# Differential attention with both score maps in one Q and one K tile, 64 rows each, and the ALiBi bias taken out of the contraction

## The chip, the cores and the metric

The kernel runs on the 8 cores of one Trainium2 chip, one batch element on each core, with no exchange between them. The metric is the time on the device of the slowest core, in microseconds (us). TensorE (PE) multiplies matrices and loads their weights (PEld), VectorE is DVE, ScalarE is ACT, GpSimd is POOL and SyncE is SP. SP and POOL also issue the DMAs.

## What is computed

A decoder block: a SwiGLU feed-forward part, then retention and differential attention side by side on the same input, a gated merge of the two, a second feed-forward part and a norm. D = 1024, 2048 tokens for each core, 8 attention heads with two score maps (m = 0, 1) of head dimension 64 and values of 128. What the change touches is this:

```python
s = jnp.einsum('bhmqd,bhmkd->bhmqk', qb, k) * scale + bias[None, :, None]   # bias = -slope_h * (qpos - kpos)
s = jnp.where(dist >= 0, s, -jnp.inf)
p = jax.nn.softmax(s, axis=-1)
a = p[:, :, 0] - lam * p[:, :, 1]
return jnp.einsum('bhqk,bhkd->bhqd', a, v)
```

The slope of head h is 2 to the power -(h+1). Each head's output then goes through an RMS norm over its 128 values.

## The kernel before, in words

The program is written out by hand for each engine, and the order of work on an engine is the order in which its functions issue it. Semaphores join the engines. The stages follow one another: setup, feed-forward 1, retention, attention, merge, feed-forward 2, output.

**Attention, by units.** `UNITS` lists the 40 pairs of a query block qb (512 queries, 4 of them) and a key tile kt (128 keys, 4*qb+4 of them) of one head. 24 units are full (512 columns); the 16 on the diagonal have 512, 384, 256 and 128 columns. Unit g of the whole stage (8 heads of 40) goes through these steps:

- `pe_diff_scores`: scores of both maps, keys on the partitions and queries along the columns, into two PSUM banks (two pairs of banks, by turns). It waits for exp g-2 (`d_exp`), which frees the banks. On the diagonal each map gets a causal mask of 128 columns, added by a matmul of `umask` with the identity (line 1229).
- `act_diff`: one exp over both banks into `d_P` (line 1282).
- `pe_diff_pv`, two units behind (`LAG`): up to 8 matmuls of 129 columns, the 129th column being the sum of the softmax (line 1243). They gather in three banks, `acc`. The first unit of a query block waits until `d_oall` of the block before has been read out of them.

**The bias in the contraction.** A map's `d_Q` and `d_K` tiles hold its 64 rows of q or k and 6 rows (`c_qx`, `c_kx`) whose products add up to the bias. Map 0 uses partitions 0 to 69. Map 1 has its data on partitions 64 to 127 and the 6 rows on 0 to 5, with zeros between, and uses all 128. So there are two Q and two K tiles for a head, and two sets of them (`qkv_set`), by turns. `sp_diff_ali` loads the 6 rows of a later head by 4 small DMAs.

**Projections.** While head h runs, PE also computes q, k and v of head h+1: 12 groups, each after the scores of a unit in `PROJ_AT` = 2, 6, 9, 12, 14, 17, 20, 23, 26, 29, 32, 35. A group is 8 matmuls of 512 columns (line 1202, eight groups) or 32 of 128 columns (line 1206, four groups), all into bank 7. The next group waits until DVE has copied the last one out (`dve_diff_evac`, lines 1292 to 1299, semaphore `d_ev`). The 12 groups of head 0 run at the end of retention, in two banks by turns, three for each retention step. Head 7 has no groups beside it.

**Epilogue** of a query block, on DVE: `dve_diff_epi1` (reciprocal and `d_oall`, which frees the accumulators) as soon as its last values are in, then, in a later step of the loop, `dve_diff_epi2`: `d_o`, squares, sum, `d_vr`, a wait for a power on POOL (`d_rms`, line 1141), and four scalings into `d_n` (line 1332). SP then transposes `d_n` by DMA.

Of the kernel before, what the change touches and what calls it, by code (L numbers as in the profile page):

```python
# [1176 lines left out]
def pe_bank7(pe, s, use):  # L1177

    k = B7.index(use) - 1
    if k >= 0:  # L1180
        pe.wait_ge(s.d_ev, 12 * B7[k][1] + B7[k][2] + 1)


def pe_diff_proj(pe, t, s, h, i):
# [3 lines left out]
    if i == 0:  # L1188
        pe.wait_ge(s.wB[kb % 2], landed(B_PARTS, kb))
    if h == 0:  # L1190
# [4 lines left out]
        bank = t.ps[i % 2]  # L1195
    else:
        pe_bank7(pe, s, ("g", h, i))
        bank = t.ps[7]
    if i < 8:
        w = wk if i % 2 else wq  # L1200
        for kc in range(KC):
            m = pe.matmul(bank[:, :], lhsT=w[:, kc, :], rhs=t.hT[:, kc, tsl(i // 2)], start=kc == 0, stop=kc == KC - 1)  # L1202
    else:
        for j in range(4):
            for kc in range(KC):
                m = pe.matmul(bank[:, j * 128:(j + 1) * 128], lhsT=t.hT[:, kc, tsl((i - 8) * 4 + j, 128)],  # L1206
                              rhs=wv[:, kc, :], start=kc == 0, stop=kc == KC - 1)
    m.then_inc(s.d_pj, 1)
# [783 lines left out]
```

## Time and profile before

| | us |
|---|---|
| runs shown | 2535.08, 2614.03, 2851.15 (median 2614.03) |
| span of the profiled execution, slowest core (core 3) | 2536.8 |
| spans of all 8 cores | 2526.4 to 2536.8 |
| attention, core 3: first scores 1089.2, last values about 1577.7 | 488 |
| PE busy over the span | 2313.2 (91%) |
| DVE, ACT, POOL busy over the span | 1229.4, 853.5, 268.1 |

Times in the rows are us from the start of the span. A PE row's own time runs to the modelled end of its last matmul, so the pace of a stream is read from the starts of the rows that follow each other. "Idle before" is the time an engine sat idle just before the instruction, and the name behind the arrow is what it waited for.

### The profile page before, as it was taken

Reading aid. Unit: us, or ns where it says so; the run is one execution under the profiler, and the core shown is the slowest. Engines: PE = TensorE matmul, PEld = TensorE weight load, DVE = VectorE, ACT = ScalarE, POOL = GpSimd, SP = SyncE. Lnnn points to the kernel's source line nnn. Section 1 sums busy time; section 2 is a strip of 40 time slices with the busy share of each in tenths; the row PEclk is TensorE's granted clock in tenths of the full one; section 3 lists DMA queues with packets and bytes.
Section 4 is the critical chain, followed back from the end, with each engine's and each line's share of the span. In section 5 each row is a group of like instructions: output and inputs, shape, how many; then the busy total and the mean of one; then the engine's idle time right before and its main releaser. Section 6 shows DMA issues by size and latency. Waiting matters only on the chain.

```text
span 2536.8 us, 43368 instructions; the slowest of 8 cores (2526.4 to 2536.8 us)
## 1 busy us (share of the span) xinstructions
PE 2313.2 (91%) x15216; PEld 1311.4 (52%) x15216; DVE 1229.4 (48%) x2276; ACT 853.5 (34%) x1327; POOL 268.1 (11%) x284
## 2 busy tenths in 40 slices
PE   6779999998999999878899998899997789999986
PEld 3333444443444444456666666688885334444433
DVE  1424424428466656755555554455556243444255
ACT  3420011025455555355555556111124311101122
POOL 1000000012011111111111101000013100000021
PEclk9899999999999999989999999999998899999988
DMA  9636434551014402232332304875653023320002
GB/s 216 86 47 102 69 60 74 75 76 17 1 31 63 74 20 30 30 54 33 31 33 31 34 20 60 195 176 149 168 160 80 16 34 50 51 44 7 17 18 116
DMA packets 167920, 167.88 MB, mean 66 GB/s; under 512 B 47200, under 2 KB 146528, under 8 KB 163616
## 3 DMA queue, kind: packets, MB, share of 16 engines
q0 software_dynamic: 111136, 85.01, 25.5%
q1 hardware_dynamic: 56576, 80.09, 10.7%
q8 instruction: 131, 2.15, 0.3%
q14 instruction: 77, 0.63, 0.1%
HBM read 225.96 MB, written 19.92 MB: 97 GB/s over the span
## 4 chain that ended last, share of the span: by engine, by line
PE 79%; DVE 8%; issue 4%; ACT 3%; DMA 3%; POOL 2%; SPq 0%; DVEq 0%; ACTq 0%; POOLq 0%
PE psum L517 12%; PE psum L488 11%; PE psum L494 11%; PE psum L838 9%; PE psum L835 4%; PE psum L1243 4%; PE psum L1457 4%; PE psum L1445 4%; PE psum L1226 4%; PE psum L1202 3%; PE psum L1206 2%; PE psum L1435 2%; PE psum L1473 2%; PE psum L674 1%; DVE rstd L385 1%
## 5 line engine op out<-in xcount | busy, mean ns | idle before, releaser
L488 PE MATMUL psum<-hT,wA 128*128 128x512 bf16 x1408 | 345.0, 389 | 36.9 <-ACT sa L543 28.4
L553 DVE TENSOR_TENSOR actb<-psum,sa 128x512 bf16<-128x512 f32 x176 | 121.3, 692 | 508.5 <-PE psum L494 480.5
L1282 ACT ACTIVATE d_P<-psum 128x1024 bf16<-128x1024 f32 (+1 forms) x320 | 276.3, 896 | 209.3 <-PE psum L1226 120.6
L543 ACT ACTIVATE sa<-psum 128x512 bf16<-128x512 f32 x176 | 104.5, 597 | 701.6 <-PE psum L488 701.6
L494 PE MATMUL psum<-hT,wA 128*128 128x512 bf16 x1408 | 334.9, 381 | 0.0
L517 PE MATMUL psum<-actb,wB 128*128 128x512 bf16 x1408 | 327.4, 385 | 7.2 <-DVE actb L553 2.0
L562 DVE SCALAR_TENSOR_TENSOR xT<-psum,gatef,xT 128x512 f32<-128x512 f32 x320 | 234.5, 749 | 98.7 <-PE psum L517 77.3
L488 PEld LDWEIGHTS psum<-hT,wA 128*128 128x128 bf16 x1408 | 139.2, 100 | 210.7 <-issue 54.4
L517 PEld LDWEIGHTS psum<-actb,wB 128*128 128x128 bf16 x1408 | 135.5, 99 | 196.9 <-issue 55.8
L494 PEld LDWEIGHTS psum<-hT,wA 128*128 128x128 bf16 x1408 | 138.7, 99 | 169.6 <-issue 6.1
L1243 PE MATMUL psum<-d_V,d_P 128*128 128x129 bf16 x2176 | 183.3, 226 | 26.0 <-DVE d_oall L1311 25.9
L1226 PE MATMUL psum<-d_Q,d_K 70*128 70x512 bf16 (+7 forms) x640 | 186.6, 361 | 15.3 <-ACT d_P L1282 15.3
L1243 PEld LDWEIGHTS psum<-d_V,d_P 128*128 128x128 bf16 x2176 | 150.0, 101 | 82.9 <-issue 38.6
L1015 DVE SCALAR_TENSOR_TENSOR r_R<-r_R,psum 128x512 f32<-128x512 f32 x120 | 82.0, 683 | 122.2 <-PE psum L901 122.2
L1512 ACT ACTIVATE m_s<-psum 128x256 f32<-128x256 f32 x128 | 47.9, 385 | 265.8 <-PE psum L1445 265.7
L1202 PE MATMUL psum<-hT,wB 128*128 128x512 bf16 x512 | 123.3, 385 | 13.6 <-DVE d_K L1296 10.5
L838 PE MATMUL psum<-wA,hT 128*128 128x512 bf16 x512 | 121.5, 380 | 4.2 <-ACT r_v L919 4.2
L1457 PE MATMUL psum<-m_gin,wA 128*128 128x256 bf16 x1024 | 122.2, 273 | 3.1 <-DMA m_gin<-ret_sp 3.1
L835 PE MATMUL psum<-hT,wA 128*128 128x512 bf16 x512 | 120.9, 379 | 0.0
L1457 PEld LDWEIGHTS psum<-m_gin,wA 128*128 128x128 bf16 x1024 | 99.9, 98 | 15.4 <-issue 3.8
L1530 DVE SCALAR_TENSOR_TENSOR xT<-psum,gatef,xT 128x256 f32<-128x256 f32 x256 | 102.7, 476 | 0.1
L1546 DVE TENSOR_TENSOR m_t<-psum,m_s 128x256 f32<-128x256 f32 x64 | 27.1, 424 | 134.5 <-PE psum L1457 111.2
(145 smaller groups left out, 2906.7 us busy)
## 6 DMA issues: line engine op xcount, KB each, us to landing
m_gin<-ret_sp SPq DMA_DIRECT2D x32, 1024.0 KB, 5.9
wA<-w_ffn_in POOLq DMA_DIRECT2D x20, 1024.0 KB, 15.1
wC<-w_cond POOLq DMA_DIRECT2D x14, 1024.0 KB, 9.7
m_din<-diff_sp SPq DMA_DIRECT2D x32, 384.0 KB, 3.3
wB<-w_ffn_out POOLq DMA_DIRECT2D x10, 1024.0 KB, 9.0
xs<-x SPq DMA_DIRECT2D x16, 512.0 KB, 11.1
ret_sp<-r_gst SPq DMA_DIRECT2D x32, 256.0 KB, 2.9
out<-ost SPq DMA_DIRECT2D x16, 512.0 KB, 2.8
```

What stands on the lines that cost most here:

```text
L488: a = pe.matmul(pa[:, :], lhsT=wa[:, kc, ft * 128:(ft + 1) * 128], rhs=t.hT[:, kc, tsl(tb)], start=kc == 0, stop=kc == KC - 1)
L494: b = pe.matmul(pb[:, :], lhsT=wb[:, kc, ft * 128:(ft + 1) * 128], rhs=t.hT[:, kc, tsl(tb)], start=kc == 0, stop=kc == KC - 1)
L517: o = pe.matmul(po[:, :], lhsT=wo[:, ft, dc * 128:(dc + 1) * 128], rhs=t.actb[q % 2][:, ft, tsl(tb)], start=(q, ft) == terms[0], stop=(q, ...
L553: dve.tensor_tensor(out=t.actb[c % 2][:, ft, tsl(tb)], in0=t.ps[2 + n % 2][:, :], in1=t.sa[n % 2][:, :], op=ALU.mult).then_inc(s.f_act[i], 1)
L562: dve.scalar_tensor_tensor(out=t.xT[:, dc, tsl(tb)], in0=t.ps[OUT_BANK[m]][:, :], scalar=t.gatef[:, i * 8 + dc:i * 8 + dc + 1], in1=t.xT[: ...
L835: i = pe.matmul(r_bank(t, p)[:, :], lhsT=w[:, kc, cc * 128:(cc + 1) * 128], rhs=t.hT[:, kc, tsl(tb)], start=kc == 0, stop=kc == KC - 1)
L838: i = pe.matmul(r_bank(t, p)[:, :], lhsT=t.hT[:, kc, tok], rhs=(wv if part == 1 else wg)[:, kc, :], start=kc == 0, stop=kc == KC - 1)
L1202: m = pe.matmul(bank[:, :], lhsT=w[:, kc, :], rhs=t.hT[:, kc, tsl(i // 2)], start=kc == 0, stop=kc == KC - 1)
L1226: i = pe.matmul(bank[:, off:512], lhsT=t.d_K[qkv_set(h)][m][r, tsl(kt, 128)], rhs=t.d_Q[qkv_set(h)][m][r, qb * 512 + off:(qb + 1) * 512], ...
L1243: i = pe.matmul(acc(t, slot, 129), lhsT=t.d_P[g % 4][:, m, j * 128:(j + 1) * 128], rhs=t.d_V[qkv_set(h)][:, kt, 0:129], start=kt == 0 and ...
L1282: act.activation(out=t.d_P[g % 4][:, :, off:512], in_=t.psum[:, 1024 * (g % 2):1024 * (g % 2 + 1)].rearrange("p (m c) -> p m c", m=2)[:, : ...
L1457: i = pe.matmul(t.ps[4 * yc + 2][:, 0:TB], lhsT=wro[:, kc, ys], rhs=t.m_gin[k % 2][:, kc, :], start=kc == 0, stop=kc == 15)
```

## The change

Both maps of a head now share one `d_Q` and one `d_K` tile: map 0 on partitions 0 to 63, map 1 on 64 to 127. A score matmul therefore contracts over one half of the rows of the array, and the two maps stand on different halves (`half`). The bias has two forms:

- heads 0 to 2 (`N_EXT` = 3): the 6 bias rows stand in tiles of their own, `d_XQ` and `d_XK`, at partitions 0 and 64 with zeros between, and two more matmuls, again one on each half, add them;
- heads 3 to 7: a column of `d.abias`, chosen by kt - 4*qb, holds the key's part of the bias for each partition and is the `bias` operand of the exp. The query's part is the same for all keys of a softmax column, and is left to the division by the sum.

The masks of a diagonal unit now stand behind the scores of both maps. DVE copies a q or k group out with one instruction over 128 partitions where two over 64 stood. POOL clears `d_XQ` and `d_XK` (128 partitions) in place of the 64 rows that it cleared before. SP loads `abias` once in the setup and the bias rows for 3 heads only. The epilogue is cut in four functions, and projection groups can be cut in pieces (`PIECES`), but each group stands whole at the place it had. The tile memory is of the same size.

```diff
 def pe_diff_scores(pe, t, s, g):
@@
+    k = qkv_set(h)
+    banks = [t.ps[2 * (g % 2) + m] for m in range(2)]
+    half = [slice(0, 64), slice(64, 128)]
+    q, kk = slice(qb * 512 + off, (qb + 1) * 512), tsl(kt, 128)
     for m in range(2):
-        r = slice(0, 70) if m == 0 else slice(0, 128)
-        bank = t.ps[2 * (g % 2) + m]
-        i = pe.matmul(bank[:, off:512], lhsT=t.d_K[qkv_set(h)][m][r, tsl(kt, 128)],
-                      rhs=t.d_Q[qkv_set(h)][m][r, qb * 512 + off:(qb + 1) * 512], start=True, stop=j < 0)
-        if j >= 0:
-            i = pe.matmul(bank[:, off:off + 128], lhsT=t.idb[:, :], rhs=t.umask[:, :], start=False, stop=True)
+        i = pe.matmul(banks[m][:, off:512], lhsT=t.d_K[k][half[m], kk], rhs=t.d_Q[k][half[m], q], start=True,
+                      stop=j < 0 and h >= N_EXT)
+    if h < N_EXT:
+        for m in range(2):
+            i = pe.matmul(banks[m][:, off:512], lhsT=t.d_XK[k][half[m], kk], rhs=t.d_XQ[k][half[m], q], start=False,
+                          stop=j < 0)
+    if j >= 0:
+        for m in range(2):
+            i = pe.matmul(banks[m][:, off:off + 128], lhsT=t.idb[:, :], rhs=t.umask[:, :], start=False, stop=True)
     i.then_inc(s.d_sc, 1)
...
 def act_diff(act, t, s):
@@
+        if g == N_EXT * NU:
+            act.wait_ge(s.const, N_CONST)
+        col = 16 * (h - N_EXT) + kt - 4 * qb + 12
@@
-                       func=AF.Exp).then_inc(s.d_exp, 1)
+                       func=AF.Exp, bias=t.abias[:, col:col + 1] if h >= N_EXT else 0.0).then_inc(s.d_exp, 1)
...
 def dve_diff_evac(dve, t, s, h, i):
@@
     elif i % 2:
-        dve.tensor_copy(out=t.d_K[k][0][0:64, tsl(i // 2)], in_=bank[0:64, :])
-        dve.tensor_copy(out=t.d_K[k][1][64:128, tsl(i // 2)], in_=bank[64:128, :]).then_inc(s.d_ev, 1)
+        dve.tensor_copy(out=t.d_K[k][:, tsl(i // 2)], in_=bank[:, :]).then_inc(s.d_ev, 1)
     else:
-        dve.tensor_scalar(out=t.d_Q[k][0][0:64, tsl(i // 2)], in0=bank[0:64, :], scalar1=0.125, scalar2=None, op0=ALU.mult)
-        dve.tensor_scalar(out=t.d_Q[k][1][64:128, tsl(i // 2)], in0=bank[64:128, :], scalar1=0.125, scalar2=None,
+        dve.tensor_scalar(out=t.d_Q[k][:, tsl(i // 2)], in0=bank[:, :], scalar1=0.125, scalar2=None,
                           op0=ALU.mult).then_inc(s.d_ev, 1)
...
 def sp_diff_ali(sp, d, t, s, h):
@@
-    sp.dma_start(out=t.d_Q[k][0][64:70, :], in_=d.qx[h]).then_inc(s.d_ali[h % 2], 16)
-    sp.dma_start(out=t.d_K[k][0][64:70, :], in_=d.kx[h]).then_inc(s.d_ali[h % 2], 16)
-    sp.dma_start(out=t.d_Q[k][1][0:6, :], in_=d.qx[h]).then_inc(s.d_ali[h % 2], 16)
-    sp.dma_start(out=t.d_K[k][1][0:6, :], in_=d.kx[h]).then_inc(s.d_ali[h % 2], 16)
+    for m in range(2):
+        sp.dma_start(out=t.d_XQ[k][64 * m:64 * m + 6, :], in_=d.qx[h]).then_inc(s.d_ali[h % 2], 16)
+        sp.dma_start(out=t.d_XK[k][64 * m:64 * m + 6, :], in_=d.kx[h]).then_inc(s.d_ali[h % 2], 16)
...
 def pool_diff_clear(pool, t, s, k):
-    pool.memset(t.d_Q[k][1][0:64, :], 0.0).then_inc(s.d_z, 1)
-    pool.memset(t.d_K[k][1][0:64, :], 0.0).then_inc(s.d_z, 1)
+    pool.memset(t.d_XQ[k][:, :], 0.0).then_inc(s.d_z, 1)
+    pool.memset(t.d_XK[k][:, :], 0.0).then_inc(s.d_z, 1)
...
 def dve_diff(dve, t, s):
@@
-        if h < 7 and u in PROJ_AT:
-            dve_diff_evac(dve, t, s, h + 1, PROJ_AT.index(u))
+        if h < 7:
+            for i, lo, hi in pieces_at(u, MID):
+                if hi == 8:
+                    dve_diff_evac(dve, t, s, h + 1, i)
+        if epi_at(g) is not None:
+            dve_diff_epi1(dve, t, s, epi_at(g))
         if epi_at(g - 1) is not None:
             dve_diff_epi2(dve, t, s, epi_at(g - 1))
-        if epi_at(g) is not None:
-            dve_diff_epi1(dve, t, s, epi_at(g))
+        elif epi_at(g - 2) is not None:
+            dve_diff_epi3(dve, t, s, epi_at(g - 2))
+        elif epi_at(g - 3) is not None:
+            dve_diff_epi4(dve, t, s, epi_at(g - 3))
```


**TensorE, head 3, units 6 to 8 of its 40.** Before: scores of unit 6, a projection group (line 1202), values (line 1243), scores and values of unit 7, and the diagonal unit 8 with its masks (line 1229).

```order
L1226 MATMUL psum<-d_Q_126,d_K_128 128x512
L1226 MATMUL psum<-d_Q_127,d_K_129 128x512
L1202 MATMUL psum<-hT,wB_50 128x512 x8
L1243 MATMUL psum<-d_V_136,d_P_137 128x129 x8
L1226 MATMUL psum<-d_Q_126,d_K_128 128x512
L1226 MATMUL psum<-d_Q_127,d_K_129 128x512
L1243 MATMUL psum<-d_V_136,d_P_138 128x129 x8
L1226 MATMUL psum<-d_Q_126,d_K_128 128x512
L1229 MATMUL psum<-umask,idb 128x128
L1226 MATMUL psum<-d_Q_127,d_K_129 128x512
L1229 MATMUL psum<-umask,idb 128x128
L1243 MATMUL psum<-d_V_136,d_P_139 128x129 x8
```


The same place now (1219 scores, 1192 projection, 1241 values, 1227 masks):

```order
L1219 MATMUL psum<-d_Q_127,d_K_128 128x512 x2
L1192 MATMUL psum<-hT,wB_50 128x512 x8
L1241 MATMUL psum<-d_V_137,d_P_138 128x129 x8
L1219 MATMUL psum<-d_Q_127,d_K_128 128x512 x2
L1241 MATMUL psum<-d_V_137,d_P_139 128x129 x8
L1219 MATMUL psum<-d_Q_127,d_K_128 128x512 x2
L1227 MATMUL psum<-umask,idb 128x128 x2
L1241 MATMUL psum<-d_V_137,d_P_140 128x129 x8
```


Each pair of score matmuls has become one row of two on the same tiles, and the two masks stand together behind them. Nothing else has moved, and the projection group stands where it did.

**TensorE, head 0, the first two units**, both on the diagonal. Before:

```order
L1226 MATMUL psum<-d_Q_130,d_K_132 128x512
L1229 MATMUL psum<-umask,idb 128x128
L1226 MATMUL psum<-d_Q_131,d_K_133 128x512
L1229 MATMUL psum<-umask,idb 128x128
L1226 MATMUL psum<-d_Q_130,d_K_132 128x384
L1229 MATMUL psum<-umask,idb 128x128
L1226 MATMUL psum<-d_Q_131,d_K_133 128x384
L1229 MATMUL psum<-umask,idb 128x128
```


Now, where line 1223 adds the bias rows:

```order
L1219 MATMUL psum<-d_Q_131,d_K_132 128x512 x2
L1223 MATMUL psum<-d_XQ_133,d_XK_134 128x512 x2
L1227 MATMUL psum<-umask,idb 128x128 x2
L1219 MATMUL psum<-d_Q_131,d_K_132 128x384 x2
L1223 MATMUL psum<-d_XQ_133,d_XK_134 128x384 x2
L1227 MATMUL psum<-umask,idb 128x128 x2
```


In heads 0 to 2 a unit thus has four score matmuls where it had two.

**VectorE, the start of a head (head 1)**: the copies of the first q group, the epilogue of the last block of the head before, then the start of the epilogue of this head's first block, and the copies of the first k group. Before:

```order
L1298 TENSOR_SCALAR d_Q_130<-psum 64x512
L1299 TENSOR_SCALAR d_Q_131<-psum 64x512
L1319 SCALAR_TENSOR_TENSOR d_o<-d_oall,neglam 128x512
L1322 TENSOR_TENSOR d_oall<-d_o 128x512
L1324 TENSOR_REDUCE d_ss<-d_oall 128x4
L1326 TENSOR_SCALAR d_vr<-d_ss 128x4
L1332 SCALAR_TENSOR_TENSOR d_n_143<-d_o,d_rms,sublnB 128x128 x4
L1309 RECIPROCAL d_rr<-psum 128x9
L1311 TENSOR_TENSOR d_oall<-psum,d_rr 128x1152
L1295 CAST d_K_132<-psum 64x512
L1296 CAST d_K_133<-psum 64x512
```


Now (1306 and 1304 copies, 1326 to 1347 the rest of an epilogue, 1316 and 1318 its start):

```order
L1306 TENSOR_SCALAR d_Q_131<-psum 128x512
L1326 SCALAR_TENSOR_TENSOR d_o<-d_oall,neglam 128x512
L1329 TENSOR_TENSOR d_oall<-d_o 128x512
L1335 TENSOR_REDUCE d_ss<-d_oall 128x4
L1337 TENSOR_SCALAR d_vr<-d_ss 128x4
L1347 SCALAR_TENSOR_TENSOR d_n_144<-d_o,d_rms,sublnB 128x128 x4
L1316 RECIPROCAL d_rr<-psum 128x9
L1318 TENSOR_TENSOR d_oall<-psum,d_rr 128x1152
L1304 CAST d_K_132<-psum 128x512
```


Each pair of copies has become one. The four parts of the epilogue stand in the order in which its two parts stood, with nothing between them that was not there before.

## Rows read from the trace of the kernel before

**Rows 1.** Mean granted clock and span, by core.

```profile
core 3: 2536.8 us, clock 0.964
```

**Rows 2.** Groups by line and form, 1089:1578: forms, xcount, busy us, mean ns, idle.

```profile
L1226 PE MATMUL psum<-d_Q,d_K 70*128 70x512 bf16 x224 | 88.5, 395 | 9.8 <-ACT d_P L1282 9.8
...
L1226 PE MATMUL psum<-d_Q,d_K 128*128 128x512 bf16 x224 | 88.3, 394 | 0.0
...
L1243 PE MATMUL psum<-d_V,d_P 128*128 128x129 bf16 x2176 | 183.3, 226 | 26.0 <-DVE d_oall L1311 25.9
...
L1243 PEld LDWEIGHTS psum<-d_V,d_P 128*128 128x128 bf16 x2176 | 150.0, 101 | 82.9 <-issue 38.6
...
L1282 ACT ACTIVATE d_P<-psum 128x1024 bf16<-128x1024 f32 x224 | 221.2, 1024 | 156.9 <-PE psum L1226 120.6 <-PE psum L1229 21.7 <-PE psum L1243 13.5
...
L1296 DVE CAST d_K<-psum 64x512 bf16<-64x512 f32 x28 | 19.4, 694 | 0.4
...
L1292 DVE CAST d_V<-psum 128x512 bf16<-128x512 f32 x28 | 19.3, 690 | 56.9 <-PE psum L1206 56.9
```

**Rows 3.** Waits of TensorE, 1089:1578: us in total, times, longest.

```profile
PE psum L1243 <- DVE d_oall L1311: 25.9, 10, 3.4
...
PE psum L1226 <- ACT d_P L1282: 15.3, 26, 1.7
...
PE psum L1202 <- DVE d_K L1296: 8.1, 14, 0.7
```

**Rows 4.** Timeline, head 5 to head 6: start, us, instruction [idle].

```profile
1405.56 0.38 PE L1226 MATMUL psum<-d_Q,d_K 70*128 70x512 bf16 x1
...
1409.91 0.68 DVE L1298 TENSOR_SCALAR d_Q<-psum 64x512 bf16<-64x512 f32 x1 [1.08 <-PE psum L1202]
...
1416.44 0.22 DVE L1309 RECIPROCAL d_rr<-psum 128x9 f32<-128x9 f32 x1
...
1418.27 1.03 PE L1243 MATMUL psum<-d_V,d_P 128*128 128x129 bf16 x8 [3.37 <-DVE d_oall L1311]
...
1468.16 0.38 PE L1226 MATMUL psum<-d_Q,d_K 70*128 70x512 bf16 x1
```

**Rows 5.** Timeline, one cycle of three full units in head 6.

```profile
1514.66 0.60 PE L1226 MATMUL psum<-d_Q,d_K 70*128 70x512 bf16 x2
...
1515.10 0.61 PE L1243 MATMUL psum<-d_V,d_P 128*128 128x129 bf16 x8
...
1515.41 2.94 ACT L1282 ACTIVATE d_P<-psum 128x1024 bf16<-128x1024 f32 x3 [1.65 <-PE psum L1226]
...
1516.58 0.59 PE L1226 MATMUL psum<-d_Q,d_K 70*128 70x512 bf16 x2
...
1517.01 1.95 PE L1206 MATMUL psum<-wB,hT 128*128 128x128 bf16 x32
...
1518.80 0.62 PE L1243 MATMUL psum<-d_V,d_P 128*128 128x129 bf16 x8
...
1519.25 0.60 PE L1226 MATMUL psum<-d_Q,d_K 70*128 70x512 bf16 x2
```

**Rows 6.** A stretch: us, PE, PEld, DVE, ACT, POOL busy, PEclk, DMA.

```profile
1418.20:1421.40 3.20, 3.13 (x21) 2.34 (x22) 2.95 (x5) 1.02 (x1) 0.00 (x0) 0.50 1.46 105
```

**Rows 7.** Timeline, exps of head 7.

```profile
1565.85 6.77 ACT L1282 ACTIVATE d_P<-psum 128x1024 bf16<-128x1024 f32 x7 [0.82 <-PE psum L1226]
```

**Rows 8.** Timeline, projections of head 0 at the end of retention.

```profile
1049.39 1.89 PE L1202 MATMUL psum<-hT,wB 128*128 128x512 bf16 x8 [1.73 <-DVE d_Q L1299]
...
1058.68 1.75 PE L1202 MATMUL psum<-hT,wB 128*128 128x512 bf16 x6 [2.43 <-DVE d_K L1296]
...
1068.70 1.95 PE L1206 MATMUL psum<-wB,hT 128*128 128x128 bf16 x32 [1.46 <-DVE d_Q L1299]
```

**Rows 9.** Groups by line and form, ScalarE, whole span.

```profile
L543 ACT ACTIVATE sa<-psum 128x512 bf16<-128x512 f32 x176 | 104.5, 597 | 701.6 <-PE psum L488 701.6
...
L967 ACT ACTIVATE r_osb<-psum,xi 128x512 f32<-128x512 f32 x64 | 43.8, 684 | 0.2
```

More of the change, by code:

```diff
@@ L1086, with pieces_at @@
 QB_LAST = [UNITS.index((qb, 4 * qb + 3)) for qb in range(NB)]
-PROJ_AT = (2, 6, 9, 12, 14, 17, 20, 23, 26, 29, 32, 35)
 ACC = 130
-def bank7_uses():
+N_EXT = 3
+MID, POST = 0, 1
+PIECES = [[(u, MID, 8)] for u in (2, 6, 9, 12, 14, 17, 20, 23, 26, 29, 32, 35)]
+def pieces_at(u, where):
     out = []
-    for g in range(7 * NU):
-        h, u = divmod(g, NU)
-        if h < 7 and u in PROJ_AT:
-            out.append(("g", h + 1, PROJ_AT.index(u)))
+    for i, parts in enumerate(PIECES):
+        lo = 0
+        for at, place, n in parts:
+            if (at, place) == (u, where):
+                out.append((i, lo, lo + n))
+            lo += n
     return out
@@ L1194, in pe_diff_proj @@
             r_wait_proj(pe, s, 190 + i)
[L1195 to L1198, printed above, removed]
+    elif lo == 0:
+        pe.wait_ge(s.d_ev, 12 * h + i)
+    bank = t.ps[i % 2 if h == 0 else 7]
     if i < 8:
         w = wk if i % 2 else wq
-        for kc in range(KC):
+        for kc in range(lo, hi):
             m = pe.matmul(bank[:, :], lhsT=w[:, kc, :], rhs=t.hT[:, kc, tsl(i // 2)], start=kc == 0, stop=kc == KC - 1)
     else:
[L1204 to L1208, printed above, removed]
+        for n in range(4 * lo, 4 * hi):
+            j, kc = divmod(n, KC)
+            m = pe.matmul(bank[:, j * 128:(j + 1) * 128], lhsT=t.hT[:, kc, tsl((i - 8) * 4 + j, 128)],
+                          rhs=wv[:, kc, :], start=kc == 0, stop=kc == KC - 1)
+    if hi == 8:
+        m.then_inc(s.d_pj, 1)
 def acc(t, slot, n):
@@ L1246, in pe_diff_pv, with pe_diff_pieces @@
     i.then_inc(s.d_pv, 1)
+def pe_diff_pieces(pe, t, s, h, u, where):
+    if h < 7:
+        for i, lo, hi in pieces_at(u, where):
+            pe_diff_proj(pe, t, s, h + 1, i, lo, hi)
 def pe_diff(pe, t, s):
@@ L1341, in dve_diff @@
     dve.memset(t.ps[6][:, 2 * ACC:3 * ACC], 1.0).then_inc(s.d_mset, 1)
-    for g in range(8 * NU + LAG + 1):
+    for g in range(8 * NU + LAG + 3):
         h, u = divmod(g, NU)
@@ L1834, in memory @@
     spare = Arena(nc, t.wA1, t.wA1 + 16384)
-    t.d_Q, t.d_K = [], []
+    t.d_Q, t.d_K, t.d_XQ, t.d_XK = [], [], [], []
     for k, place in enumerate((f, spare)):
-        t.d_Q.append([place(f"d_Q{k}{m}", [128, S], BF16) for m in range(2)])
-        t.d_K.append([place(f"d_K{k}{m}", [128, S], BF16) for m in range(2)])
+        t.d_Q.append(place(f"d_Q{k}", [128, S], BF16))
+        t.d_K.append(place(f"d_K{k}", [128, S], BF16))
+        t.d_XQ.append(place(f"d_XQ{k}", [128, S], BF16))
+        t.d_XK.append(place(f"d_XK{k}", [128, S], BF16))
     last_P = f("d_P3", [128, 2, 512], BF16)
```

51 lines of the change are left out of this document (28 added, 23 removed).

## The prediction

> **What bounds the kernel now.** I read the spans and clocks of the cores first: core 3 is the slowest, 2536.8 us at a mean clock of 0.964 [rows 1]. The sum below is made against that execution. Of the runs shown, 2535.08 us is like it; their median, 2614.03, and the third, 2851.15, are longer by amounts that this trace does not contain, so my number is for an execution like the profiled one.
>
> The change touches the attention stage and the end of retention before it. The timeline gives a head 1468.16 - 1405.56 = 62.6 us [rows 4]. What PE must do in it follows from the paces of one cycle [rows 5]: two score matmuls of 512 columns take 1515.10 - 1514.66 = 0.44, so 0.22 each; eight value matmuls 1519.25 - 1518.80 = 0.45, so 0.056 each; a projection group 1518.80 - 1517.01 = 1.79. The scores of a head are 24 full units and 16 diagonal ones with 10 units' worth of columns, 34 x 0.44 = 15.0; values 272 x 0.056 = 15.2; masks 32 x 0.056 = 1.8; groups 12 x 1.79 = 21.5. Together 53.5 of 62.6: PE sets the pace in most of a head.
>
> The rest is in the waits of TensorE [rows 3]. The longest ones are at the start of a head: values wait 3.37 us at 1418.27 for `d_oall`, because DVE comes to it only after the copies of the first q group and the whole epilogue of the last block [rows 4]. After that wait the granted clock is 0.50, which is 1.2 of 2.4 GHz, for the next stretch [rows 6]. Scores wait 15.3 us for exps, and projection groups 8.1 us, in 14 waits of at most 0.7, for a copy out of bank 7 [rows 3]. Head 7 has no groups, and there the exps go one behind the other, 6.77/7 = 0.97 us each [rows 7], where a full unit needs 0.44 + 0.45 of PE: ACT is its bound. An exp's own time there and elsewhere, 1.02 [rows 2], overlaps the next.
>
> **The change, part by part.**
>
> *Copies (DVE).* A copy of 64 x 512 takes 694 ns, and one of 128 x 512, that of the values, 690 [rows 2]. So two become one at the price of one, 0.69 less. At the start of heads 1 to 6 the copies lie on the chain that ends the 3.37 us wait, 1409.91 to 1418.27 [rows 4]: 6 x 0.69 = -4.1. The 14 waits for bank 7 are no longer than the copy that goes: -8.1. At the end of retention three groups of head 0 wait 1.73, 2.43 and 1.46 us for such copies [rows 8]: 3 x 0.69 = -2.1. Together **-14.3**. The ends are 0, if something else ends those waits just as late, and this.
>
> *Paired scores, heads 3 to 7.* The two matmuls of a unit now use different halves of the array's rows, different partitions and different banks. The trace has no such pair: its forms of 70 and of 128 rows both take 0.39 us of their own [rows 2], so fewer rows alone save nothing, and all gain must come from running side by side. A pair then costs between 0.22 and 0.44; since the two share nothing, I take 0.22. That is 34 x 0.22 = 7.5 us of a head. Not all of it counts. Units 3 to 6 stand before the wait for `d_oall`, which DVE ends: 0.7 off. And in a cycle of three full units the exps come in: today a cycle is 1519.25 - 1514.66 = 4.59; in it PE works 3 x 0.89 + 1.79 = 4.46 and idles 0.13. The exp begins 1515.41 - 1515.10 = 0.31 after its scores, lasts 2.94/3 = 0.98, and the scores that it lets go start 0.19 after it [rows 5]. With a pair of 0.22 the cycle is 0.22 + 0.31 + 0.98 + 0.19 + 0.22 + 1.79 + 0.45 = 4.16, a gain of 0.43 and not of 0.66; over some 7 cycles 1.6 are lost. So 7.5 - 0.7 - 1.6 = 5.2 a head, times 4 = -21 in heads 3 to 6. In head 7 ACT hides it: -1 for the starts of blocks. Together **-22**.
>
> *Heads 0 to 2.* Four half matmuls are two pairs: 0.44 a unit, as before. **0**.
>
> *Going between the halves and the full array.* Every unit now has half-height scores between full-height masks, values or groups: two switches a unit, 80 a head. The trace shows none. Each may cost D. The lower end is 0. The upper end is a matmul that must end before the next weights load: its own 0.226 less its pace of 0.056, 0.17, and a weight load of 0.10 [rows 2, 5], 0.27 together. I take D = 0.06, the time that 128 columns take to pass an array of 128 rows by the pace of the values, since the array has at least to empty.
>
> The Trainium skill (TensorEngine Tiling (Array Packing), Key Properties) says that changing the tiling mode drains TensorE, which speaks against this change. The skill (TensorE: Matmul & The Clock Gate, Single matmul latency) gives 398 cycles at 2.4 GHz on top of the columns, from which D would be 0.166, an estimate. By my 0.06 the sum is 2521; by the full drain it is the third rival's 2575. No run here shows either.
>
> 8 of the 80 switches stand before the wait for `d_oall` and hide in it. Heads 0 to 2: 72 x 0.06 = 4.3, less the idle 7 x 0.13 = 0.9, is 3.4, times 3 = 10. Heads 3 to 6: a cycle on the exp chain (0.36 above PE's 3.80) takes up 4 of its 6 switches, so 4.3 - 7 x 4 x 0.06 = 2.6, times 4 = 10. Head 7: 0.67 + 0.12 is still under 0.97, 0. Together **+21**.
>
> *Exp with a bias column.* It was a constant. An activation of 512 columns with a factor for each partition takes 684 ns against 597 [rows 9], so the ends are 0 and 0.09 an exp: on the 7 cycles of heads 3 to 6 and the 40 exps of head 7, 0 to +6. The number of elements is the same, so I take 0.
>
> *At nothing:* POOL's clears (of tiles that only the bias DMAs wait for, ahead of a head's start), fewer bias DMAs on SP, one more constant load in the setup, the epilogue in four parts (the same order on DVE). If `abias` came late it would show only at head 3.
>
> **Sum:** 2536.8 - 14.3 - 22 + 21 = 2521 us, 0.6% faster.
>
> **Rivals.**
>
> 1. *The pairs do not run side by side.* Speaks for it: no row shows a pair. The -22 goes, heads 0 to 2 have 6.8 us more each (7.5 - 0.7) = +20, and the switches cost 3.4 in all seven heads, +24: 2536.8 - 14.3 + 20 + 24 = 2566.
> 2. *Switches cost more than a drain and decide: slower by over 2%.* At each of them PE waits for the last matmul's end and then loads weights, D = 0.20 to 0.27. The cost is 3(72D - 0.9) + 4(72D - 2.5): at D = 0.10 it eats the 36 us of gain, at 0.20 it gives 2588 (+2%), and at 0.27, with 5 us in head 7, 2629. For it: weights now load ahead, beside the matmuls, which a switch may forbid. Against: it needs nothing at all to overlap.
> 3. *A full drain, D = 0.17* (the matmul's own time less its pace): +74 in place of +21, 2575. The skill's rule of the drain, named above, is this one.
> 4. *More gain:* the half-clock stretch behind the 3.37 us wait [rows 6] goes away in the seven heads that have it, at 1.6 us each, -11, and switches are free: 2536.8 - 36 - 11 = 2489 to 2500. Against: DVE's chain ends that wait, and PE gets to it earlier too, so it stays about 3 us.
>
> **How the numbers follow.** Forecast (D up to 0.10, pairs side by side), 2500 to 2537: 0.62. Rival 1: 0.08. Rival 2: 0.09. Rival 3 (D 0.10 to 0.20): 0.14. Rival 4: 0.07. The predicted time is 2521. The range reaches from 2500, nearly all switches free, to 2590, which takes in rivals 1 and 3; 0.16 is left out. A change of 2%, 51 us, is about what a measurement of this kernel tells from none. Faster by that (below 2486) needs more than every gain at once: 0.04. Slower (above 2588) is rival 2 and a tail: 0.10. Within: 0.86.
>
> **What would show each step.** In heads 3 to 6 a cycle of three full units should be near 4.3 us, where 4.16 means free switches and 4.8 a full drain; in heads 0 to 2 about 4.8. The start of the second matmul of a pair should lie close to that of the first. The wait for `d_oall` should stay near 3 us and a clock of 0.50 behind it. The waits of projections for copies should be gone, and a copy of 128 x 512 should take 0.69 us. Head 7 should be as long as before. I am wrong if a pair takes the time of two, if values start more than 0.1 us late behind each pair, or if exps with the column take longer than 0.98.

## The result, and the profile after

The changed kernel takes 0.9964 of the time of the kernel before, with a 95% interval of 0.9951 to 0.9978: 9 us less. Its lowest time is 2527.05 us against 2535.08. Medians are not compared: several runs of each kernel, 2614.03 and 2851.15 among them, had the cores of one die at a lower clock. A second set of runs of the same file gave 0.9963 (0.9946 to 0.9979).

The profiled executions are 2536.8 us before and 2525.4 after, 11.4 less:

```profile
span 2525.4 us, 43756 instructions; the slowest of 8 cores (2520.2 to 2525.4 us)
...
PE 2325.2 (92%) x15456; PEld 1280.6 (51%) x15456; DVE 1181.1 (47%) x2212; ACT 869.4 (34%) x1327; POOL 268.2 (11%) x284
```

The head of the page. PE works 12 us longer than before, with 240 matmuls more, and the span is shorter all the same.

I divide the span at the start of the first exp of each head and the end of the last one, on the slowest core of each execution (core 3 before, core 1 after; us). "Forecast" is the prediction's sum, laid out over the same stretches: copies -2.1 at the end of retention, -3.5 - 1.4 and -4.6 - 2.8 in the heads, with the switches and the pairs.

| stretch | before | after | difference | forecast |
|---|---|---|---|---|
| up to the first exp | 1091.8 | 1087.4 | -4.4 | -2.1 |
| heads 0 to 2 | 61.1, 63.0, 64.2 | 64.7, 65.2, 64.4 | +6.0 | +5 |
| heads 3 to 6 | 62.6, 63.7, 62.6, 63.7 | 58.7, 60.2, 59.1, 60.7 | -13.8 | -18 |
| head 7 | 44.7 | 45.6 | +0.9 | -1 |
| behind it | 959.4 | 959.4 | 0 | 0 |

The cores differ in the first row: the first exp starts at 1090.2 to 1094.1 before, 1092.0 on the mean of the eight, and at 1085.0 to 1090.9 after, 1087.4 on the mean. The sum is near the forecast, but not its terms. The groups by line and form of the attention stage (columns as in [rows 2]):

```profile
L1219 PE MATMUL psum<-d_Q,d_K 64*128 64x512 bf16 x448 | 89.4, 394 | 7.5 <-ACT d_P L1291 7.1
...
L1223 PE MATMUL psum<-d_XQ,d_XK 64*128 64x512 bf16 x168 | 32.2, 379 | 0.0
...
L1291 ACT ACTIVATE d_P<-psum,abias 128x1024 bf16<-128x1024 f32 x140 | 147.7, 1113 | 70.8 <-PE psum L1219 61.2 <-PE psum L1227 9.7
...
L1291 ACT ACTIVATE d_P<-psum 128x1024 bf16<-128x1024 f32 x84 | 84.8, 1023 | 63.5 <-PE psum L1223 49.8 <-PE psum L1227 9.4 <-PE psum L1241 2.5
...
L1306 DVE TENSOR_SCALAR d_Q<-psum 128x512 bf16<-128x512 f32 x28 | 19.3, 691 | 44.6 <-PE psum L1192 44.5
...
L1304 DVE CAST d_K<-psum 128x512 bf16<-128x512 f32 x28 | 19.2, 687 | 52.0 <-PE psum L1192 52.0
```

A copy of 128 x 512 takes 687 to 691 ns, as forecast. An exp with the column takes 1113 ns where one without takes 1023: 0.09 more, the upper end of my bounds. A cycle of three full units in head 6, which answers to [rows 5]:

```profile
1502.51 0.39 PE L1219 MATMUL psum<-d_Q,d_K 64*128 64x512 bf16 x2
1502.83 0.63 PE L1241 MATMUL psum<-d_V,d_P 128*128 128x129 bf16 x8
1503.39 0.39 PE L1219 MATMUL psum<-d_Q,d_K 64*128 64x512 bf16 x2
...
1504.32 0.39 PE L1219 MATMUL psum<-d_Q,d_K 64*128 64x512 bf16 x2
1504.64 1.96 PE L1196 MATMUL psum<-wB,hT 128*128 128x128 bf16 x32
1506.44 0.62 PE L1241 MATMUL psum<-d_V,d_P 128*128 128x129 bf16 x8
1506.99 0.39 PE L1219 MATMUL psum<-d_Q,d_K 64*128 64x512 bf16 x2
```

The exps of the same cycle, on ACT:

```profile
1503.06 3.12 ACT L1291 ACTIVATE d_P<-psum,abias 128x1024 bf16<-128x1024 f32 x3 [1.35 <-PE psum L1219]
```

Two matmuls of 64 rows together take 0.39 us of their own, where two of 70 and 128 rows took 0.60: they do run side by side. But the values start 1502.83 - 1502.51 = 0.32 after the pair, 0.10 more than the 0.22 of one matmul. And the next pair starts 1503.39 - 1502.83 = 0.56 after the values, 0.11 more than the 0.45 of eight of them. So a switch costs 0.10 to 0.11 us, in both directions. That the 0.10 belongs to the switch and not to the pair shows in heads 0 to 2 (rows below), where a pair follows a pair: the second starts 1204.47 - 1204.24 = 0.23 after the first, and the full-height matmuls 1204.78 - 1204.47 = 0.31 after the second. The cycle of head 6 is 1506.99 - 1502.51 = 4.48 (4.59 before, 4.3 forecast). In heads 0 to 2 it is 1209.32 - 1204.24 = 5.08 (4.59 before, 4.8 forecast):

```profile
1204.24 0.39 PE L1219 MATMUL psum<-d_Q,d_K 64*128 64x512 bf16 x2
1204.47 0.38 PE L1223 MATMUL psum<-d_XQ,d_XK 64*128 64x512 bf16 x2
1204.78 1.96 PE L1196 MATMUL psum<-wB,hT 128*128 128x128 bf16 x32
1206.58 0.62 PE L1241 MATMUL psum<-d_V,d_P 128*128 128x129 bf16 x8
...
1209.32 0.39 PE L1219 MATMUL psum<-d_Q,d_K 64*128 64x512 bf16 x2
```

The start of head 5 answers to [rows 4]. DVE, with the copy of the first q group and the start of the next epilogue:

```profile
1404.28 0.69 DVE L1306 TENSOR_SCALAR d_Q<-psum 128x512 bf16<-128x512 f32 x1 [1.13 <-PE psum L1192]
...
1410.22 0.21 DVE L1316 RECIPROCAL d_rr<-psum 128x9 f32<-128x9 f32 x1
```

PE, with the values that waited and the next scores:

```profile
1412.04 0.61 PE L1241 MATMUL psum<-d_V,d_P 128*128 128x129 bf16 x8 [2.74 <-DVE d_oall L1318]
1412.59 0.39 PE L1219 MATMUL psum<-d_Q,d_K 64*128 64x512 bf16 x2
```

The stretch behind the wait, with the columns of [rows 6]:

```profile
1412.20:1415.40 3.20, 3.20 (x37) 2.01 (x35) 2.50 (x5) 2.26 (x3) 0.23 (x1) 1.00 1.37 128
```

This wait for `d_oall` is 2.74 us where it was 3.37, and the granted clock stays at 1.00 (2.4 GHz) behind it. It is the longest of heads 1 to 6: the others are 2.34, 1.99, 2.39, 2.39 and 2.39, where before all six were 3.37. On the mean a wait is 1.0 us shorter, more than the 0.69 of the copy. Before, the clock fell to 0.50 (1.2 GHz) around this wait in every head from 1 to 6 of the slowest core, for 3.4 or 6.8 us; now it does so in heads 4 and 6, for 3.4. Head 4 has a wait of 2.39, shorter than that of head 5:

```profile
1351.45 0.61 PE L1241 MATMUL psum<-d_V,d_P 128*128 128x129 bf16 x8 [2.39 <-DVE d_oall L1318]
...
1352.90:1356.30 3.40, 3.40 (x20) 1.82 (x20) 1.84 (x5) 2.58 (x3) 1.03 (x1) 0.50 1.49 135
```

The length of the wait alone therefore does not decide. Over all eight cores the clock fell in 43 of the 48 heads from 1 to 6 before, and in 15 of 48 now. One of the five without a fall is head 4 on core 4 of the kernel before, behind the same wait of 3.37:

```profile
1355.46 0.61 PE L1243 MATMUL psum<-d_V,d_P 128*128 128x129 bf16 x8 [3.37 <-DVE d_oall L1311]
...
1355.50:1361.80 6.30, 6.30 (x72) 4.69 (x72) 4.56 (x11) 3.35 (x5) 1.03 (x1) 1.00 1.61 148
...
1363.32 1.89 PE L1202 MATMUL psum<-hT,wB 128*128 128x512 bf16 x8 [0.89 <-DVE d_Q L1299]
```

That head takes 62.1 us, where heads 3 to 6 of the slowest core take 62.6 with 3.4 us at half clock and 63.7 with 6.8. So a fall costs the kernel before 0.5 to 1.6 us a head. It is no more because the heads without a fall have a wait for a copy (0.89 above) that the others do not have. In the changed kernel a head without a fall takes 58.7 to 59.2, and a fall adds 1.5. The waits of TensorE in the stage:

```profile
PE psum L1241 <- DVE d_oall L1318: 19.7, 10, 2.7
PE psum L1219 <- ACT d_P L1291: 12.1, 24, 1.5
```

No projection group in the stage waits for a copy any more.

### The profile page after: what moved, and what is told of

Its sections match the earlier page's. It is cut to its first block, busy times and chain, and to the rows that moved or that the text cites. A ratio compares the mean times of both kernels' runs of the same rounds, so it can differ in the third digit from the quotient of the medians.

```text
span 2525.4 us, 43756 instructions; the slowest of 8 cores (2520.2 to 2525.4 us)
## 1 busy us (share of the span) xinstructions
PE 2325.2 (92%) x15456; PEld 1280.6 (51%) x15456; DVE 1181.1 (47%) x2212; ACT 869.4 (34%) x1327; POOL 268.2 (11%) x284
## 4 chain that ended last, share of the span: by engine, by line
PE 83%; DVE 6%; issue 3%; ACT 3%; DMA 2%; POOL 1%; SPq 0%; DVEq 0%; ACTq 0%; POOLq 0%
PE psum L517 12%; PE psum L488 12%; PE psum L494 11%; PE psum L838 9%; PE psum L1241 5%; PE psum L835 4%; PE psum L1192 4%; PE psum L1466 4%; PE psum L1478 4%; PE psum L1219 3%; PE psum L1196 2%; PE psum L1456 2%; PE psum L1494 2%; PE psum L674 1%; DVE rstd L385 1%
## 5 line engine op out<-in xcount | busy, mean ns | idle before, releaser
L1291 ACT ACTIVATE d_P<-psum,abias 128x1024 bf16<-128x1024 f32 x200 | 187.5, 985 | 97.4 <-PE psum L1219 61.2
L1241 PE MATMUL psum<-d_V,d_P 128*128 128x129 bf16 x2176 | 180.6, 224 | 20.0 <-DVE d_oall L1318 19.7
L1241 PEld LDWEIGHTS psum<-d_V,d_P 128*128 128x128 bf16 x2176 | 135.7, 99 | 77.1 <-issue 66.7
L1291 ACT ACTIVATE d_P<-psum 128x1024 bf16<-128x1024 f32 (+1 forms) x120 | 106.0, 895 | 87.9 <-PE psum L1223 49.8
L1219 PE MATMUL psum<-d_Q,d_K 64*128 64x512 bf16 (+3 forms) x640 | 117.3, 361 | 12.6 <-ACT d_P L1291 12.1
```

The lines of the kernel that those rows point to most:

```text
L1219: i = pe.matmul(banks[m][:, off:512], lhsT=t.d_K[k][half[m], kk], rhs=t.d_Q[k][half[m], q], start=True, stop=j < 0 and h >= N_EXT)
L1241: i = pe.matmul(acc(t, slot, 129), lhsT=t.d_P[g % 4][:, m, j * 128:(j + 1) * 128], rhs=t.d_V[qkv_set(h)][:, kt, 0:129], start=kt == 0 and ...
L1291: act.activation(out=t.d_P[g % 4][:, :, off:512], in_=t.psum[:, 1024 * (g % 2):1024 * (g % 2 + 1)].rearrange("p (m c) -> p m c", m=2)[:, : ...
```

## The experiments

The theory when they began (A): a pair costs the time of one matmul, a switch 0.11 us, the bias column 0.09 an exp, and the rest of the gain came through the clock, because the wait at the start of a head got shorter. (The last part is too strong, as the heads without a fall above show; the expectations below were written with it.) Its rival (B): switches are free, the exps with their column set the pace, and the clock did not matter.

### Scores of heads 3 to 7 over all 128 rows

```diff
+    part = half if h < N_EXT else [slice(0, 128)] * 2
-        i = pe.matmul(banks[m][:, off:512], lhsT=t.d_K[k][half[m], kk], rhs=t.d_Q[k][half[m], q], start=True,
+        i = pe.matmul(banks[m][:, off:512], lhsT=t.d_K[k][part[m], kk], rhs=t.d_Q[k][part[m], q], start=True,
```

> The changed kernel, but in heads 3 to 7 both score matmuls of a unit contract over all 128 rows of the shared tiles (so the two maps are added up and their scores are not the reference's). No half-height matmul is left in these heads: nothing runs side by side, and nothing switches. Theory A (a pair costs the time of one matmul, and each change between halves and full array costs 0.11 us): a cycle of three full units in heads 3 to 6 goes from 4.47 to 4.68, because the exps with their column are then its chain (0.43 + 0.31 + 1.07 + 0.19 + 0.43 + 1.79 + 0.45); diagonal units get shorter by about 0.08 each; together within 4 us of the changed kernel's 2527. Theory B (switches are free, the cycle of 4.47 is the chain of exps with the column): all of the pairs' gain goes, 5 us a head, 2547.

Measured: ratio 1.0024 (0.9983 to 1.0065), lowest 2532.29, span 2532.1. The timeline of PE in head 6:

```profile
1510.16 0.59 PE L1220 MATMUL psum<-d_Q,d_K 128*128 128x512 bf16 x2
1510.59 0.62 PE L1242 MATMUL psum<-d_V,d_P 128*128 128x129 bf16 x8
1511.05 0.59 PE L1220 MATMUL psum<-d_Q,d_K 128*128 128x512 bf16 x2
...
1512.17 0.59 PE L1220 MATMUL psum<-d_Q,d_K 128*128 128x512 bf16 x2
1512.60 1.95 PE L1196 MATMUL psum<-wB,hT 128*128 128x128 bf16 x32
1514.39 0.62 PE L1242 MATMUL psum<-d_V,d_P 128*128 128x129 bf16 x8
1514.84 0.59 PE L1220 MATMUL psum<-d_Q,d_K 128*128 128x512 bf16 x2
```

From scores to values 0.43 and from values to scores 0.46: the 0.10 and the 0.11 are gone, and with them the running side by side. The cycle is 4.68, the sum that A gave. Heads 3 to 6 take 61.2 to 61.6 us, 1.7 more on the mean than with pairs (with the clock's part in it), not 5. Without a fall of the clock head 3 takes 59.7 (core 2) against 58.7 to 58.8 with pairs, 1.0 more. So in PE's own work the pairs save about what the switches cost (34 x 0.22 = 7.5 us against 80 x 0.105 = 8.4 a head); what they gain is that the exp can start 0.1 us earlier and the next scores too. The whole is 5 us slower than the changed kernel by the lowest times, where A allowed 4, and 15 by the ratios, whose intervals nearly touch. The waits for `d_oall` of heads 3 to 6 are 2.34 to 2.69 us here, those of the changed kernel or a little less, and yet the clock falls in all four on the slowest core, and in 36 of 48 heads over all cores in place of 15.

### Both maps on the same half

```diff
+    part = half if h < N_EXT else half[:1] * 2
```

with the same use of `part`.

> The changed kernel, but in heads 3 to 7 both score matmuls use rows 0 to 63 (so both maps get the scores of map 0, which is not the reference's). The switches stay, the two halves do not. Theory A: from the first of the two to the values goes from 0.32 to 0.54 us, a full cycle from 4.47 to 5.1, 25 us in heads 3 to 6 and some 3 in head 7: 2555. Rival (half-height matmuls are quick one after another too, whatever half they are on): cycle 4.47, 2527.

Measured: ratio 1.0158 (1.0103 to 1.0214), lowest 2580.25. Timeline of PE on core 0:

```profile
1506.35 0.60 PE L1220 MATMUL psum<-d_Q,d_K 64*128 64x512 bf16 x2
1506.88 0.63 PE L1242 MATMUL psum<-d_V,d_P 128*128 128x129 bf16 x8
1507.44 0.60 PE L1220 MATMUL psum<-d_Q,d_K 64*128 64x512 bf16 x2
```

Two stretches of core 0, the last 18 us before the clock falls and the 37 us behind (head 7 begins at 1545.2), columns as in [rows 6]:

```profile
1530.00:1548.00 18.00, 16.63 (x189) 10.58 (x190) 3.90 (x7) 12.26 (x13) 0.00 (x0) 1.00 0.04 9
1549.00:1586.00 37.00, 34.84 (x190) 16.88 (x187) 12.40 (x27) 19.55 (x20) 7.52 (x8) 0.50 0.75 97
```

Two matmuls of 64 rows on one half take 0.60 of their own, and the values start 0.53 behind: 0.22 later than with two halves, and the switches are still there. So it is the two halves that make a pair quick, and fewer rows alone saved nothing here. Cycles are 5.0 to 5.1, as A said. The time went 25 us beyond A's 2555, most of it in head 7, for which A had 3 us: PE was busy 16.63 of 18 us at a clock of 1.00, with a wait of 0.92 at the start of head 7, and then the granted clock fell to 0.50 for the next 37 us, with PE busy 34.84 of them. The waits for `d_oall` of heads 3 to 6 are only 1.9 to 2.3 us in this kernel, and the clock falls in some of them too. On core 0 (span 2561.5) head 7 takes 60.2 us, on core 5, the slowest (2581.5), 72.9, against 45.6 in the changed kernel.

### The exp without its column

```diff
-                       func=AF.Exp, bias=t.abias[:, col:col + 1] if h >= N_EXT else 0.0).then_inc(s.d_exp, 1)
+                       func=AF.Exp, bias=0.0).then_inc(s.d_exp, 1)
```

> The changed kernel, but the exps of heads 3 to 7 have a bias of 0.0 in place of the column (so the ALiBi bias is left out there). Theory A (cycles of heads 3 to 6 are bound by PE with its switches): exps of 1024 columns go from 1.11 to 1.02 us, cycles stay within 0.03 of 4.47, head 7 is 3 to 4 us shorter: 2523. Theory B (the exp is the chain of the cycle): cycles 4.38, a further 3 to 6 us: 2518.

Measured: ratio 0.9931 (0.9902 to 0.9960), lowest 2524.40, so 3 to 8 us below the changed kernel. All 224 full exps of the stage are alike again:

```profile
L1291 ACT ACTIVATE d_P<-psum 128x1024 bf16<-128x1024 f32 x224 | 220.5, 1024 | 145.9 <-PE psum L1219 70.3 <-PE psum L1223 49.8 <-PE psum L1227 21.0
```

Full cycles in heads 3 to 6 are 4.43 against 4.48, 0.04 below A's 4.47 and 0.05 above B's 4.38. PE's own chain with its switches is 3 x (0.32 + 0.55) + 1.80 = 4.41, so without the column PE is all but their bound, and the column adds 0.05 to them and not 0.09. The lowest time lies 1 us above A's 2523. Head 7 did not get shorter by 3 to 4 us (45.7): the granted clock was at 0.50 for about 10 us of it, but so it was in head 7 of the changed kernel. What the column alone costs head 7 stays open.

### Two copies again

```diff
-        dve.tensor_copy(out=t.d_K[k][:, tsl(i // 2)], in_=bank[:, :]).then_inc(s.d_ev, 1)
+        dve.tensor_copy(out=t.d_K[k][0:64, tsl(i // 2)], in_=bank[0:64, :])
+        dve.tensor_copy(out=t.d_K[k][64:128, tsl(i // 2)], in_=bank[64:128, :]).then_inc(s.d_ev, 1)
```

and the same for `d_Q`.

> The changed kernel, but each q or k group is copied out by two instructions over 64 partitions again, into the same tile. Theory A with the clock: the wait for d_oall at the start of heads 1 to 6 goes from 2.7 to 3.4 us, and the granted clock falls to 0.50 behind it in most of them, as in the kernel before; 14 us for the copies (0.69 at each of six waits, the waits for bank 7, the end of retention) and some 6 to 10 us for the clock: 2548. Rival (the copies' time alone): 2541, with the clock at 1.00 behind the waits. Rival (copies hidden): 2528.

Measured: ratio 1.0072 (1.0031 to 1.0112), lowest 2548.47, 21 us above the changed kernel. PE at the start of head 5:

```profile
1430.87 1.03 PE L1241 MATMUL psum<-d_V,d_P 128*128 128x129 bf16 x8 [3.33 <-DVE d_oall L1320]
1431.83 0.60 PE L1219 MATMUL psum<-d_Q,d_K 64*128 64x512 bf16 x2
```

The stretch around it:

```profile
1429.80:1436.40 6.60, 5.31 (x35) 3.37 (x37) 4.89 (x9) 2.56 (x3) 1.57 (x2) 0.50 1.28 78
```

The wait is 3.33 us again, and the clock falls to 0.50 around it, in every head from 1 to 6 of the slowest core (40 of 48 over all cores). So the one copy in place of two is worth 21 us to the changed kernel by the lowest times, and 27 by the ratios. A gave 14 of it to the time of the copies and the rest to the clock, and that split is wrong. Head 5 on core 0 has no fall behind its wait:

```profile
1426.25 0.61 PE L1241 MATMUL psum<-d_V,d_P 128*128 128x129 bf16 x8 [3.33 <-DVE d_oall L1320]
...
1426.40:1432.40 6.00, 5.95 (x64) 3.72 (x63) 4.29 (x10) 3.40 (x4) 1.03 (x1) 1.00 1.37 140
```

It takes 62.2 us, where head 5 without a fall takes 59.1 in the changed kernel: 3.1 us a head for the copies alone. And 62.2 is what such a head took in the kernel before (62.1), so in heads 3 to 6 the pairs, the switches and the column together come to nothing. Without the one copy, the pairs, the bias column and the four score matmuls of heads 0 to 2 together are a loss of 13 us against the kernel before, by the lowest times.

### The changed kernel again, and late scaling

```diff
 def dve_diff_epi2(dve, t, s, e):
+    if e >= 1:
+        dve.wait_ge(s.d_nrm, e)
...
-        elif epi_at(g - 3) is not None:
-            dve_diff_epi4(dve, t, s, epi_at(g - 3))
+        elif epi_at(g - 4) is not None:
+            dve_diff_epi4(dve, t, s, epi_at(g - 4))
```

> The changed kernel as it is, for comparisons on this chip: 0.9964 of the kernel before within 0.002. Theory A: full cycles 4.47 in heads 3 to 6 and 5.08 in heads 0 to 2; the granted clock falls behind the wait for d_oall in some heads only. Theory B (the clock did not matter for the result): the same half-clock stretches as in the kernel before, in every head, in this execution.

> The changed kernel, but the last part of the epilogue (the wait for POOL's power and the four scalings, dve_diff_epi4) stands one step later, behind the start of the next block's epilogue. Theory A: the wait for d_oall at the start of heads 1 to 7 goes from 2.7 to about 0.3 us, with 1.3 for the power and 1.1 for the scalings off its chain; 2.4 x 7 = 17 us, and 3 to 6 for the half-clock stretches that are left in heads 4, 6 and 7: 2505. Rival (something else ends these waits, the exps or the copies): 2525.

The changed kernel: 0.9963 (0.9946 to 0.9979), cycles 4.48 and 5.08, and the same stretches of half clock as in its first profile, in heads 4, 6 and 7. Against B, they are not those of the kernel before; but this shows that the clock changed, not that the gain came from it.

Late scaling has no ratio here, and comes again below. Its trace (core 3, span 2505.7) has no wait for `d_oall` above 1.0 us, and 3.9 in all in place of 19.7. Heads 3 to 6 take 56.3 to 56.4 us each, and from head 1 on the clock falls in head 7 alone.

### The old layout in heads 0 to 2

```diff
+        if h < N_EXT:
+            r = slice(0, 70) if m == 0 else slice(0, 128)
+            kt_, qt_ = (kt_, qt_) if m == 0 else (t.d_XK[k], t.d_XQ[k])
+        i = pe.matmul(banks[m][:, off:512], lhsT=kt_[r, kk], rhs=qt_[r, q], start=True, stop=j < 0)
```

The bias rows, the zeros (with VectorE's wait for them ahead of head 0's copies, which the changed kernel does not have) and the two copies for these heads are those of the kernel before.

> Heads 0 to 2 with the tiles, the matmuls of 70 and 128 rows and the two copies of the kernel before, heads 3 to 7 with the pairs and the bias column of the changed kernel. Theory A (a switch costs 0.11): full cycles of heads 0 to 2 go from 5.08 to 4.59, 16 us in all; two copies again for heads 0 to 2 give back 7 (2 at the end of retention, 3 in waits of heads 0 and 1, 2 for the clock in head 1): 2518. Rival (the four score matmuls of heads 0 to 2 cost as little as two, and their loss is something else): 2530 or more, by the copies.

Measured: 0.9939 (0.9921 to 0.9956), lowest 2521.38, 6 us below the changed kernel (9 expected). Full cycles of heads 0 to 2 are 4.59, and the three heads take 60.9 + 63.0 + 60.5, 9.9 less; the first exp comes at 1096.4 and not 1087.4 on the slowest cores, which gives most of it back. On the mean of the eight cores it is 1092.8 against 1087.4, 5.4 later, where I had allowed 2 for the copies at the end of retention. The kernel with two copies everywhere, which lacks the wait for the zeros, has 1091.5, so the copies are most of it.

> Both edits, the mixed layout and the late scaling. Theory A: the gains add up, with the wait for d_oall too short for the clock to fall: 2505 - 16 + 5 = 2494, with no half-clock stretch from head 1 to head 6. Rival (late scaling and the mixed layout gain from the same clock): 2500 or more.

Measured: 0.9840 (0.9823 to 0.9857), lowest 2496.73. This is the lowest time of the study (2 us above A's 2494):

```profile
span 2496.1 us, 43332 instructions; the slowest of 8 cores (2483.1 to 2496.1 us)
```

Its waits for `d_oall`:

```profile
PE psum L1243 <- DVE d_oall L1329: 5.5, 6, 1.5
```

The waits are 5.5 us in all, and from head 1 to head 6 the clock does not fall. In head 7 it does.

### Late scaling in the kernel before

The same move in the kernel before, whose second part of the epilogue is cut in front of the wait for the power:

```diff
+def dve_diff_epi4(dve, t, s, e):
+
     dve.wait_ge(s.d_pow, e + 1)
...
         if epi_at(g) is not None:
             dve_diff_epi1(dve, t, s, epi_at(g))
+        if epi_at(g - 4) is not None:
+            dve_diff_epi4(dve, t, s, epi_at(g - 4))
```

> The kernel before, with only the late scaling: the wait for POOL's power and the four scalings stand behind the start of the next block's epilogue. Theory A (the wait for d_oall and the clock behind it cost the kernel before 4 us a head): the wait at the start of heads 1 to 6 goes from 3.37 to 0.9 us, the granted clock no longer falls behind it, units 6 to 9 of these heads take 5.6 in place of 9.5 to 10.2 us: 25 us, and 3 in head 7: 2508. Rival (the wait's 2.5 us alone, with the clock still at 0.50 behind it): 2518.

> The changed kernel with the late scaling once more, for its ratio to the kernel before. Theory A: 2506 and 0.988. If before_late is as fast as this, then with the start of a head put right the change gains nothing: the pairs save as much in heads 3 to 6 as their switches cost in heads 0 to 2. Rival (the pairs' gain is apart from the clock): this one is 8 us or more below before_late.

Measured: before with late scaling 0.9863 (0.9846 to 0.9879), lowest 2501.68. The changed kernel with it 0.9901 (0.9867 to 0.9935), lowest 2506.63. PE at the start of head 5 in the first of them:

```profile
1396.20 0.61 PE L1243 MATMUL psum<-d_V,d_P 128*128 128x129 bf16 x8 [0.91 <-DVE d_oall L1311]
```

Its waits in the stage:

```profile
PE psum L1226 <- ACT d_P L1282: 15.3, 26, 1.7
...
PE psum L1243 <- DVE d_oall L1311: 8.8, 10, 0.9
```

The wait is 0.91 as expected, and from head 1 to head 7 the clock does not fall, on any core. From the exp of unit 6 to that of unit 9 it takes 5.60 us where it took 9.6 to 10.6. The time is 6 us below A's 2508. One part that A left out: the waits for copies out of bank 7 went from 9.4 to 3.0 us too, so the 35 us are not the one wait and its clock alone. With the start of a head put right in both, the changed kernel is not faster than the kernel before but 5 us slower by the lowest times (the intervals just overlap). Here the terms of heads 1 to 6 stand without the clock: heads 0 to 2 take 62.2 to 64.8 us with the change and 58.0 to 58.5 without, 15.1 more in all; heads 3 to 6 56.3 against 57.7, 5.5 less; head 7 43.3, with two falls of the clock, against 39.7 with none; up to the first exp 1090.2 against 1096.8 (1087.3 against 1093.4 on the mean of the cores). That settles it for the rival: its "8 us or more below" did not come. The mixed layout with late scaling has a lowest time 5 us below before with late scaling, but the intervals (0.9823 to 0.9857 and 0.9846 to 0.9879) overlap, so a gain from pairs in heads 3 to 7 alone is not shown.

## Why the prediction was right or wrong

**The direction and the size.** 2521 was forecast against 2536.8, a gain of 16; the profiled execution gained 11.4 and the ratio says 9 (6 to 12). The direction held, and the size was off by nearly a factor of two. The chance went to a change within 2%, which it is. Behind the sum stand errors of both signs, and that they nearly cancel is luck.

**Copies: the direction right, the size too small.** A copy of 128 x 512 takes 0.69, the waits for bank 7 are gone, and the waits at the start of heads 1 to 6 went from 20.2 to 14.2 us, 6.0 less and not 4.1. At the end of retention the gain was 4.4 and not 2.1: four waits of PE for copies are 1.0, 0.8, 0.8 and 0.8 there, in place of 1.73, 2.43, 1.46 and 1.13. (VectorE's wait for POOL's zeros, which stood ahead of these copies and is gone, is worth little: the kernel with two copies lacks it too, and its first exp is at 1091.5 on the mean against 1092.0 before.)

**Paired scores: the mechanism right.** Two matmuls take 0.39 us of their own, and only on two different halves (on one half 0.60); a pair behind a pair starts 0.23 after it, near the 0.22 of the sum. In the array the trace agrees with the Trainium skill (TensorE: Matmul & The Clock Gate, Part 3), by which matmuls on different row groups run concurrently.

**Switches: the term that was mis-sized.** "I take D = 0.06" was the failing step, and with it the +21 for going between the halves and the full array: each costs 0.10 going out and 0.11 coming back. By my own formula, 3(72D - 0.9) + 4(72D - 2.5), D = 0.105 gives 40 us in place of 21. The argument that the array has only to empty was not enough. For heads 0 to 6 the two kernels with late scaling give a second figure: 9.6 us more with the change, though 5.4 us of waits for `d_oall` and 3.0 for copies are gone, so pairs and switches together cost 18; the formula gives -21 + 40 = 19. The Trainium skill (TensorEngine Tiling (Array Packing), Key Properties) says that changing the tiling mode drains TensorE, and this trace shows a cost at each change. The estimate of 0.166 that the prediction worked out from the latency formula of the Trainium skill (TensorE: Matmul & The Clock Gate, Single matmul latency) is too high for it, and the measured 0.10 to 0.11 decides. It is at the lower edge of rival 3's range (D 0.10 to 0.20), whose 2575 did not come, and far from rival 2's 0.20.

**Exp with a bias column: "I take 0" was wrong.** It is 0.09, the bound that the row of line 967 gave. In the cycles it costs only 0.05, as PE's own chain with the switches (4.41) lies close below the 4.48.

**The wait and the clock behind it: "it stays about 3 us" and "a clock of 0.50 behind it" were wrong.** Rival 4 had the fall of the clock going away, at 0.07. The waits came out at 2.0 to 2.7 us, and on the slowest core the fall went away in heads 1, 2, 3 and 5. From the exp of unit 6 to that of unit 9, heads 1 to 6 take 7.1 to 8.0 us where they took 9.6 to 10.6, 1.9 to 3.2 less a head, of which the shorter wait is 1.0 on the mean.

**What paid for the switches.** With D = 0.105 the prediction's sum would be 2540, and the execution took 2525.4: 15 us are to be found. The larger part is the copies, not the clock. They brought 2.3 us more than the sum had at the end of retention and 1.9 at the starts of heads. The waits for bank 7, which the sum took at 1.2 us a head, are 2.1 to 2.3 in heads 1 to 6 of the kernel before in which the clock does not fall, so 7 us more over seven heads (an estimate from these heads). The clock has the rest, some 3.5 us: falls cost the slowest core 0.5 to 1.6 us in each of six heads before, about 6.5 in all, and 1.5 in each of two now (an estimate from heads of the same number with and without a fall). The run with two copies shows that the copies bring back both, the waits and most of the falls. What besides the waits decides about a fall was not settled: with all 128 rows it fell in 36 of 48 heads at waits no longer than the changed kernel's.

**Head 7: wrong by a little.** It was to be as long as before and is 0.9 longer. With late scaling it is 3.6 longer than in the kernel before with the same move, with its exps at 1.11; how much of that is the column and how much the switches and the clock was not taken apart.
